# Building the diagonal weights of a convolution in their own slot, in a ring of 8 instead of 11

### What does this kernel compute?

```python
def causal_dwconv(x, w, b):
    width, ch = w.shape
    y = lax.conv_general_dilated(
        x, w[:, None, :].astype(x.dtype), window_strides=(1,),
        padding=((width - 1, 0),), dimension_numbers=("NWC", "WIO", "NWC"),
        feature_group_count=ch)
    return y + b

def conformer_conv(u, b_glu, w_dw, b_dw, ln_g, ln_b):
    u = u + b_glu
    a, gate = jnp.split(u, 2, axis=-1)
    v = a * jax.nn.sigmoid(gate)
    v = causal_dwconv(v, w_dw, b_dw)
    v = layernorm(v, ln_g, ln_b)
    return jax.nn.silu(v)

def memory_attention(q, mem_k, mem_v):
    ...
    logits = jnp.einsum("bshd,bmhd->bhsm", qh, kh).astype(jnp.float32) * (HEAD_DIM ** -0.5)
    p = jax.nn.softmax(logits, axis=-1).astype(vh.dtype)
    o = jnp.einsum("bhsm,bmhd->bshd", p, vh)
    return o.reshape(b, s, MEM_WIDTH)
```

### Which lines change?

The diagonals of slot s are issued by ScalarE in slot s itself, ahead of that slot's exponential, and no longer in slot s-1. Those of slot 0 are issued behind the copy of the memory values (`by_token`) instead of ahead of it. The ring of diagonals has 8 buffers instead of 11, so the last three of a slot wait until TensorE has used the first three. On VectorE the 10 taps of a slot are issued together at the slot's start; they were five at the start and five behind the scaling of the probabilities.

```diff
-        DIAGS = TAPS_PER_SLOT
+        DIAGS = 8
         diag = wk(8448, DIAGS, P)
...
-                    if base == 0 and s + 1 < n + 3:
-                        diags(s + 1)
+                    if base == 0:
+                        diags(s)
                     if s < n:
                         e, kind = s % 3, units[s][0]
...
             upto(("mv", 0))
+            by_token(("mv", 0), mvv[:, 0, :, :], 0)
             act.wait_ge(ident_loaded, 16)
-            diags(0)
-            by_token(("mv", 0), mvv[:, 0, :, :], 0)
             attention(0, [("mem", 0, h) for h in range(4)], [NMB, NMB + 1])
...
                     if base == 0 and s < n + 3:
-                        taps(TAPS_IN_SLOT // 2)
+                        taps(TAPS_IN_SLOT)
                     if s >= 4 and (s - 4) % 2 == 1:
...
-                    if base == 0 and s < n + 3:
-                        taps(TAPS_IN_SLOT // 2)
                     if s in pieces:
                         upto(pieces[s][0])
```

### What did one profiled run look like?

One profiled execution on the slowest core, in us unless ns is written; L12 is line 12 of the kernel. 1 busy time (PEld: TensorE's weight loads), 2 busy tenths in 40 slices (PEclk: granted clock), 3 DMA queues, 4 the chain that ended last, 5 costly groups with the idle time before them and its releaser, 6 DMA issues.

```text
span 1292.0 us, 19500 instructions
## 1 busy us (share of the span) xinstructions
PE 1244.0 (96%) x8068; PEld 1112.0 (86%) x8068; DVE 889.9 (69%) x1358; ACT 640.1 (50%) x1015; POOL 12.4 (1%) x28
## 2 busy tenths in 40 slices
PE   6999899999999999999999999899899999999996
PEld 6988798999898769899999987687798989999885
DVE  5995678877755557887779666645485656666664
ACT  6563645555534335555555344425534545555453
POOL 0000000000000000000000000000000000000000
PEclk9999999999989999999999999999899899999998
DMA  9610445555342223455545544443355632222341
GB/s 387 233 66 5 160 166 193 199 193 188 139 155 106 99 98 131 156 211 188 195 164 176 191 155 185 165 160 131 133 196 195 228 109 97 98 99 98 130 169 60
DMA packets 28567, 200.54 MB, mean 155 GB/s; under 512 B 3392, under 2 KB 3520, under 8 KB 4928
## 3 DMA queue, kind: packets, MB, share of 16 engines
q1 hardware_dynamic: 28480, 199.30, 42.2%
HBM read 198.24 MB, written 1.05 MB: 154 GB/s over the span
## 4 chain that ended last, share of the span: by engine, by line
PE 82%; DVE 8%; issue 5%; ACT 4%; DMA 0%; DVEq 0%; POOL 0%; POOLq 0%; ACTq 0%; SPq 0%
PE bank L710 23%; PE bank L712 22%; PE bank L711 22%; PE bank L858 3%; DVE WL L1595 3%; ACT WH L1216 3%; PE bank L1190 1%; PE bank L1165 1%; PE bank L922 1%; PE bank L1156 1%; PE bank L1173 1%; PE bank L1188 1%; DVE work L1732 1%; DVE work L1728 1%; PE bank L914 1%
## 5 line engine op out<-in xcount | busy, mean ns | idle before, releaser
L1595 DVE TENSOR_TENSOR WL<-RAW,WH 128x2048 fp32r<-128x2048 f32 x180 | 411.6, 2289 | 173.7 <-ACT WH L1216 172.9
L1216 ACT ACTIVATE WH<-RAW 128x2048 fp32r<-128x2048 f32 x180 | 343.2, 1910 | 225.2 <-PE bank L712 221.7
L710 PE MATMUL bank<-XH,WH 128*128 128x256 f32 x1264 | 361.6, 286 | 17.9 <-DVE WL L1799 11.8
L711 PE MATMUL bank<-XL,WH 128*128 128x256 f32 x1264 | 358.2, 283 | 0.0
L712 PE MATMUL bank<-XH,WL 128*128 128x256 f32 x1264 | 358.0, 283 | 0.0
L710 PEld LDWEIGHTS bank<-XH,WH 128*128 128x128 f32 x1264 | 242.9, 192 | 22.4 <-DVE XL L1792 11.8
L711 PEld LDWEIGHTS bank<-XL,WH 128*128 128x128 f32 x1264 | 243.1, 192 | 0.5
L712 PEld LDWEIGHTS bank<-XH,WL 128*128 128x128 f32 x1264 | 243.0, 192 | 0.0
L710 PE MATMUL bank<-WH,MH 128*128 128x512 f32 (+1 forms) x544 | 202.5, 372 | 10.6 <-DVE work L2037 4.0
L712 PE MATMUL bank<-WH,ML 128*128 128x512 f32 (+1 forms) x544 | 199.9, 368 | 0.0
L711 PE MATMUL bank<-WL,MH 128*128 128x512 f32 (+1 forms) x544 | 199.8, 367 | 0.0
(11 more groups left out here) (256 smaller groups left out, 1557.7 us busy)
## 6 DMA issues: line engine op xcount, KB each, us to landing
RAW<-wstream SPq DMA_DIRECT2D x181, 1024.0 KB, 4.8
con<-consts SPq DMA_DIRECT2D x1, 1681.0 KB, 13.5
work<-xT_in SPq DMA_DIRECT2D x1, 1024.0 KB, 4.8
x<-x_in SPq DMA_DIRECT2D x1, 1024.0 KB, 11.0
work<-mem_in SPq DMA_DIRECT2D x1, 1024.0 KB, 15.9
xn<-memT_in SPq DMA_DIRECT2D x1, 1024.0 KB, 13.7
out_dram<-xn SPq DMA_DIRECT2D x2, 512.0 KB, 2.7
par<-params SPq DMA_DIRECT2D x1, 858.0 KB, 14.2
```

The lines of the kernel that those rows point to most:

```text
L710: mm(o, ah, bh, start=start, stop=False)
L711: mm(o, ah, bl, start=False, stop=False)
L1216: act_fn(WH[:, t % RING, :], RAW[:, t % RING, :], ACT.Copy).then_inc(w_rounded, 1)
L1595: tt(WL[:, t % RING, :], RAW[:, t % RING, :], WH[:, t % RING, :].bitcast(F32), ALU.subtract).then_inc(w_split, 1)
```

### How long did it take before?

| | |
|---|---|
| median of 3 runs | 1294.36 us (1293.94 to 1296.68) |
| the profiled execution | 1293.94 us, span 1292.0 us |
| mean granted clock of TensorE | 0.985 of full speed |
| busy, TensorE matmul | 1244.0 us (96% of the span) |
| busy, VectorE | 889.9 us (69%) |
| busy, ScalarE | 640.1 us (50%) |

### Faster or slower?

The kernel now needs 1.0% more time.

The changed kernel takes 1308.89 us (1308.8 to 1309.37), the kernel before 1295.32 us (1293.94 to 1296.68) on the same chip: the ratio is 1.0105, with a 95% interval of 1.0088 to 1.0124. It became slower by about 13.6 us, where 11 were forecast and the range ended at 1308.0. The profiled execution took 1308.61 us, its span is 1306.7 us against 1292.0.

The account below looks back on a forecast made before the run. TensorE was taken to bound the stretch from 67 to 112 us. A serial loop losing 10.1 us, plus about 1 us for hand-offs and restarts, gave 1294.4 + 11 = 1305.4 us, range 1303.0 to 1308.0.

Parts of the forecast that it names:

- TensorE sets the end of this stretch, and the lead is what feeds it: Between 67 and 112 us TensorE's blocks follow almost without a gap, because ScalarE builds each slot's diagonals a slot early.
- A serial loop of about 8.0 us a slot, and 10.1 us lost by slot 5: First four slots: slot 1's taps start 5.3 us late, then three pitches of 8.0 us; slot 5 at 109.9 against 99.78.
- About 1 us for a dozen hand-offs and the restarts of a drained TensorE: In the serial loop of slots: an estimated addition of about 1 us for some dozen hand-offs and TensorE's restarts.
- Eight buffers instead of 11 cost nothing: Ring of diagonals: the smaller ring costs nothing, since one tap takes 0.45 us, longer than a diagonal.
- The shift stays in the stretch behind: Behind the slots: the layer norm hangs on the last taps, so the whole loss stays, 1294.4 + 11 us.
- the weight conversion that might have absorbed it: Rival: the 2.30 us conversion at 137.01 already bounds the stretch behind 112 us, time stays 1294.4; chance of same 0.03.

### Why the direction and the loop were right and the size was short

The kernel became slower by 13.6 us (1295.32 to 1308.89). The main cause is the lost lead of ScalarE's diagonals, the weight matrices without which TensorE can't start its 11 convolution taps of a slot: they now come behind the exponential of the slot before, which waits for the maximum of scores that TensorE makes behind its own taps. So the slots became a loop in which the engines wait for each other. With the place of the diagonals moved alone, ring and VectorE's taps left as they were, the kernel took 1311.12 us; with the changed kernel's 8 buffers and the diagonals built as far ahead as these reach it took 1298.25 us.

- **TensorE sets the end of this stretch, and the lead is what feeds it.** Right. In the changed kernel's trace all of TensorE's waits for engines there, 10.1 us in six, are for diagonals. The first, 1.3 us in slot 0, cost nothing, because VectorE comes to that slot's maximum at 76.74 us as it did before (76.67).
- **A serial loop of about 8.0 us a slot, and 10.1 us lost by slot 5.** Right in size. The pitch is 8.21 us where the clock is full (taps 5.02, scores 1.07, maximum 0.70, exponential 1.02, one diagonal 0.30, the rest hand-offs). From the first maximum of scores to the mean behind the attention, the loop costs 10.9 us in four kernels that have it, once the slow taps are taken out: 10.89 with the full change, 10.88 with the diagonals' place alone, 10.87 with TensorE's two longest waits filled, 10.88 with the longest filled.
- **About 1 us for a dozen hand-offs and the restarts of a drained TensorE.** This is the step that failed. The loop measured 10.9 us, 0.8 more than the 10.1 counted, so hand-offs and the like used up nearly all of that 1 us, and the restarts cost 3.36 us by themselves. No row of the kernel before shows a restart there, as its clock is 1.00 from 67 to 150 us. The taps of slots 1 and 2 were counted at 4.95 us each, as at full clock; they took 6.70, because the granted clock fell from 2.4 to 1.2 GHz in the taps behind waits of 3.8 and 2.1 us: 2 x 1.68 = 3.36 us. With those two waits filled by matmuls whose results nobody reads, the clock stayed full there, the taps took 5.02 us and the kernel 1304.84 us. The loop and the falls together are 10.89 + 3.36 = 14.25 us, all that was measured between the two points.
- **Eight buffers instead of 11 cost nothing.** Right, as long as a slot's diagonals are built in that slot: the loop cost 10.88 us with 11 buffers and 10.89 with 8, and ScalarE's only wait for a used buffer, 1.7 us near the end, held up nobody. With the lead given back, 8 buffers reach only 8 taps ahead, and the stretch is 1.98 us longer than in the kernel before. That isn't shown to be the ring's alone: slot 0's diagonals still come 1.3 us late there, and by the trace that would cost about 1.5 us with 11 buffers too, an estimate.
- **The shift stays in the stretch behind.** Right. The mean's first matmul comes 14.3 us later, and the weight conversion that might have absorbed it moved with the layer norm, from 137.01 to 151.37 us. The whole span is 14.7 us longer, which includes further falls of the clock in both kernels: behind that conversion alone the changed kernel lost another 1.6 us (14.36 to 16.00), and later stretches gave most of it back.

The Trainium skill, in "TensorE: Matmul & The Clock Gate", section "HAM oscillation — how this bites in real kernels", tells of a loop whose wait for the next tile lets the clock fall, so that each tile starts at half speed. The trace agrees in kind, with a clock of 0.52 and 0.51 behind two waits, but not for each slot: behind the waits of 1.54, 0.54 and 0.76 us in slots 3 to 5 of the changed kernel it stayed at 1.00.

What stays open is what decides which wait brings a fall: with the longest wait, slot 1's, filled alone, two falls remained, now in slots 2 and 3, and cost 3.08 us.

### What carries over to other kernels?

Where one in-order engine feeds another, ask what stands ahead of the feed in its queue: a feed issued one slot early hides behind the consumer, the same feed behind an instruction that waits for the consumer turns the pipeline into a loop. The loss per slot is then the sum of the hops (here 2.1 us for maximum, exponential, one diagonal and hand-offs), less what other work of the consumer fits into the wait: with turns and values in it, slot 4 waited only 0.54 us. A hop can also be late by its own engine's queue, as VectorE's first maximum was by 1.7 us. How far ahead the feed was issued mattered here by 12 us, while 8 or 11 buffers made no difference to the loop. When a change opens new waits on TensorE, add a term for the clock to the sum: here 3.4 us on top of 10.9.

### What did the runs show of the hardware?

The length of a single wait did not decide whether TensorE's clock fell. It fell behind a wait of 2.1 us in the full change, and stayed full behind one of 2.13 us with the diagonals' place alone moved. Behind 1.54 us, in slot 3, it fell in two kernels (the diagonals' place alone moved; the longest wait alone filled) and stayed full in two others (the full change; both long waits filled): the same instructions took 6.70 and 5.02 us. Behind the attention, at the same weight matmul, it stayed full behind 3.13 us in the kernel before, and fell behind 3.16 us in the changed kernel (0.59 of full speed over 4 us). Filling the longest wait moved a fall to a later slot instead of removing it. With the clock at half for a part of them, 11 taps of 5.02 us took up to 8.00 us.

The diagonals on ScalarE take 0.39 us each, but 11 of them 3.31: one that follows another adds 0.29 us ((3.31 - 0.39) / 10), so two overlap by 0.10 us. The chain counts 0.30 us for the first of a slot, which follows the exponential. The Trainium skill, in "ScalarE: Activation LUTs", section "What ACT_TABLE_LOAD costs", says that activations back to back overlap by about 93 ns; the 0.10 us here agrees.
